# State outputs stored from SyncE's queue between the weight loads instead of near the end

## The chip, the cores and the metric

The kernel runs as one program on all 8 cores of a Trainium2 chip, four on each die. Every core computes its own share of the tokens with the same weights; nothing is exchanged between cores. The metric is the device time of the slowest core, in microseconds, as a median over executions. A profile is one further execution, recorded by the hardware profiler; its "span" is the time from the first to the last instruction of a core. Engines are named as in the profile: PE (matmul) and PEld (its weight loads), DVE (vector), ACT (scalar), POOL (GpSimd) and SP (SyncE). "SPq" and "ACTq" are the instruction streams of SP and ACT where they do something other than compute, such as issuing a DMA. All DMAs of a core run on the same 16 DMA engines.

## The reference

A two-layer trunk, run for a prompt group (256 positions) and a sample group (8 sequences of 4 positions), all in float32:

```python
# every layer: x += 0.5*SwiGLU(rms(x)); x += Mixer(rms(x)); x += 0.5*SwiGLU(rms(x))
# layer 0: Mixer = convolution heads (31 taps and 3 taps); layer 1: Mixer = causal pooling, windows 2/4/8/16
y = rmsnorm(x, final_norm_g)
return (y_prompt, y_sample,
        new_conv_a_prompt, new_conv_b_prompt, new_pool_prompt,   # last 30 / 2 / 15 rows
        new_conv_a_sample, new_conv_b_sample, new_pool_sample)
```

Besides y, the kernel therefore has to return state: the last rows that went into the two convolutions of layer 0, and the last 15 normalised rows that went into the pooling of layer 1. All of the convolution rows are known when layer 0's mixer is through, the pooling rows when layer 1's mixer begins; neither depends on what comes after.

## The kernel before

Each core holds 76 prompt positions (with their overlap) and 4 sample positions, at most 80 tokens. The weights, 154 MB in all, lie in HBM as one long array `stream` of 128 partitions, in the order in which they are used, and each core reads all of it once. SP alone issues these loads: a first one of 128 x 2048 elements (1 MB), then 70 loads of 128 x 4096 elements (2 MB, called a unit), then 13 pieces of falling size, from 1 MB down to 128 KB (`TAIL_PIECES`). Loads are numbered from 0. They go into a ring of nine units in SBUF (tile `w_sb`, with one spare unit besides). Ahead of load i SP waits for two things: that PE has used what lies in the place (`room(i)`), and that load i - 2 has landed (`landed(i - FLIGHT)`, L425), so that two loads are in flight at any time. The pieces of the tail follow the same rule (L439).

The other engines work behind the loads. PE multiplies a chunk when its load has landed; ACT and DVE do norms, activations and products between the matmuls. The convolutions of layer 0 run on ACT, POOL and DVE around 100 to 165 us. When they are done, POOL packs the rows of both convolution states into tile `taps_sum_sb` (named `states` in the code, L490), which nothing writes after that. Layer 1's mixer builds its normalised rows in `h_c` (L1184), which also stays untouched to the end, as does `hist_c`, the old pooling rows loaded near the start.

The outputs are four arrays: `y` (256 KB), `states` (144 KB), `new_c` (the new pooling rows, two transfers of 64 KB) and `old_c` (the old rows that stay in the state, two transfers of 22 KB). Before, all of them are stored near the end. SP stores `states` after all loads have been issued, once piece 7 of the tail has landed (`STORES_AFTER`, L443 to L445). ACT waits for the same piece and issues the four pooling stores (L651 to L658) between its last two squares: L649, the square of the left three quarters of the last row block, and L660, that of the right quarter, which waits for PE's last matmul. From L660 on, the end is one chain: the square's sum through PE (L947), root (ACT, L605), reciprocal (DVE, L1154), scaling (ACT L665 and DVE L1220), then the two stores of `y` (SP L447, ACT L667) and SP's wait for all seven stores (L448).

Of the kernel before, what the change touches and what calls it, by code (L numbers as in the profile page):

```python
# [28 lines left out]
PROMPT, SEQS, STEP = 256, 8, 4  # L29
D = 1024  # L30
KD = D // P
# [5 lines left out]
HA, HB, HC = TAPS_A - 1, TAPS_B - 1, 15  # L37
# [11 lines left out]
TL = TOKENS - LATE  # L49
B_LATE = LATE - HB  # L50
ROWS = 64
# [23 lines left out]
LATE_FFN_BASE = (A_BASE + A_CHUNKS, A_BASE + A_CHUNKS + LATE_FFN_CHUNKS, C_BASE + 1)  # L75
# [51 lines left out]
KEPT_A, KEPT_B, KEPT_C = FULL - HA, FULL - B_LATE - HB, TL - 32  # L127
# [16 lines left out]
def chunk_cols(c):  # L144

    if KF <= c < A_BASE:
        return DOWN // 2
    if c >= LEFT_BASE:
        return 4 * (LEFT if c < RIGHT_BASE else RIGHT)
    for base in LATE_FFN_BASE:  # L150
        if base + 2 * KD <= c < base + len(ROUNDS) * KD:
            return 4 * ROUNDS[2]
    return PAIR


CHUNK_AT = [sum(chunk_cols(c) for c in range(n)) for n in range(CHUNKS + 1)]
# [32 lines left out]
TAIL = LOAD_AT.index(TAIL_BEGIN)  # L189
TAIL_PIECES = (2048, 2048, 1536, 1024, 1536, 1024, 768, 768, 512, 256, 256, 256, 256)  # L190
TAIL_AT = [TAIL_BEGIN + sum(TAIL_PIECES[:n]) for n in range(len(TAIL_PIECES) + 1)]
STORES_AFTER = len(TAIL_PIECES) - 6
assert TAIL_AT[-1] == END and {*LOAD_AT[TAIL:]} <= {*TAIL_AT}
FLIGHT = 2
GAP = P
# [3 lines left out]
def load_of(column):  # L199

    return sum(at <= column for at in LOAD_AT) - 1


def loads_begun_by(c):

    return [i for i in range(LOADS) if load_of(CHUNK_AT[c] - 1) < i <= load_of(CHUNK_AT[c + 1] - 1)]


def used_for(unit):

    i = next(i for i in range(LOADS) if i != SPARE_LOAD and PLAN[i][1] <= unit < PLAN[i][1] + PLAN[i][2])
    end = PAIR if i == 0 else LOAD_AT[i] + (unit + 1 - PLAN[i][1]) * UNIT
    return next(c for c in range(CHUNKS) if CHUNK_AT[c + 1] >= end) + 1
# [8 lines left out]
def place(column):  # L222

    i = load_of(column)
    unit = RING if i == SPARE_LOAD else PLAN[i][1] % RING
    return unit * UNIT + column - LOAD_AT[i]


def build(nc, a):
    ctx = ExitStack()  # L230
    with ctx:
        def sb(name, shape):
            return ctx.enter_context(nc.sbuf_tensor(f"{name}_sb", shape, F32))

        def sem(name):
            return ctx.enter_context(nc.semaphore(name))
# [28 lines left out]
        states = taps_sum[:, :, :, :].rearrange("p n b t -> p (n b t)")[:, 0:STATES]  # L265
# [31 lines left out]
        hist_c = sb("hist_c", [P, HALF])  # L297
        h_c = sb("h_c", [P, HALF])
# [46 lines left out]
        hist_c_landed = sem("hist_c_landed")  # L345
# [6 lines left out]
        tail_landed = [sem(f"tail_landed{i}") for i in range(len(TAIL_AT) - 1)]  # L352
# [47 lines left out]
        h_ready = sem("h_ready")  # L400
# [3 lines left out]
        states_packed = sem("states_packed")  # L404
        stored = sem("stored")
# [5 lines left out]
        @block.sync  # L411
        def _(sp):
            def fetch(lo, hi):

                at = place(lo)
                return sp.dma_start(w[:, at:at + hi - lo], a["stream"][:, lo:hi])  # L416

            def room(i):

                column, unit, n = PLAN[i]  # L420
                if i != SPARE_LOAD and unit + n > RING:
                    sp.wait_ge(w_used, used_for(unit + n - 1 - RING))

            def landed(i):
                sp.wait_ge(w_landed[i % LANDINGS], 16 * (i // LANDINGS + 1))  # L425

            for i in range(TAIL):
                room(i)
                if i >= FLIGHT:
                    landed(i - FLIGHT)  # L430
                fetch(LOAD_AT[i], LOAD_AT[i + 1]).then_inc(w_landed[i % LANDINGS], 16)
            for part in range(len(TAIL_AT) - 1):
                lo = TAIL_AT[part]
                if lo in LOAD_AT:
                    room(load_of(lo))
                ahead = lo - (FLIGHT - 1) * UNIT
                pieces = sum(end <= ahead for end in TAIL_AT[1:])
                if pieces:
                    sp.wait_ge(tail_landed[pieces - 1], 16)  # L439
                else:  # L440
                    landed(load_of(ahead) - 1)
                fetch(lo, TAIL_AT[part + 1]).then_inc(tail_landed[part], 16)
            sp.wait_ge(tail_landed[STORES_AFTER], 16)  # L443
            sp.wait_ge(states_packed, 2)
            sp.dma_start(a["states"], states).then_inc(stored, 16)  # L445
            sp.wait_ge(y_second, 1)
            sp.dma_start(a["y"][:, Y_COLS[1]], y[:, Y_COLS[1]]).then_inc(stored, 16)  # L447
            sp.wait_ge(stored, 16 * 7)  # L448
# [45 lines left out]
        def _(act):  # L494
# [136 lines left out]
            def mixer_c():  # L631
# [16 lines left out]
            act.wait_ge(w_used, RIGHT_BASE)  # L648
            act.activation(squares2[:, 0:LEFT], bank(LEFT_BANK, LEFT), ACT.Square,  # L649
                           accum_out=square_sum[:, 0:1]).then_inc(squared2, 1)  # L650
            act.wait_ge(tail_landed[STORES_AFTER], 16)  # L651
            act.wait_ge(h_ready, 1)
            for h in range(2):
                rows_c = slice(h * ROWS + KEPT_C, h * ROWS + TL)
                act.dma_start(a["new_c"][h], h_c[rows_c, :]).then_inc(stored, 16)
            act.wait_ge(hist_c_landed, 32)
            for h in range(2):
                act.dma_start(a["old_c"][h], hist_c[h * ROWS + STEP:h * ROWS + HC, :]).then_inc(stored, 16)  # L658
            act.wait_ge(w_used, CHUNKS)  # L659
            act.activation(squares2[:, LEFT:HALF], bank(RIGHT_BANK, RIGHT), ACT.Square,  # L660
                           accum_out=square_sum[:, 1:2]).then_inc(squared2, 1)
# [723 lines left out]
```

## Time and profile before

| what | us |
|---|---|
| median of 3 runs | 468.92 (468.65 to 468.96) |
| profiled execution, own time | 466.76 |
| its span on the slowest core (core 1) | 465.0 |
| spans of the 8 cores | 463.4 to 465.0 |
| PE busy / PEld busy | 364.2 / 185.3 |
| DVE / ACT / POOL busy | 62.1 / 68.5 / 15.9 |
| moved by DMA | 155.81 MB, mean 335 GB/s |

In the profile a line such as "L936 PE MATMUL psum<-w_sb,hidden_room_sb" names the line of the kernel, the engine, the operation, and the tile written with the tiles read. "DMA share" is the mean busy share of the core's 16 DMA engines in a stretch of time: 1.00 means that all sixteen carried packets all the time, so that share times length is DMA engine time, per engine. q1 is the DMA queue of SP, q10 that of ACT. The profiled execution is 2.16 us shorter than the median of the runs; 1.76 us of its time lie outside the span.

### The profile page before, as it was taken

To read this page: it belongs to the slowest core of one execution; us is meant where nothing else is said; L and a number is where in the kernel's file an instruction comes from. 1 tells how busy PE (TensorE), PEld (TensorE's weight loads), DVE (VectorE), ACT (ScalarE), POOL (GpSimd) and SP (SyncE) were. 2 spreads that over 40 slices of the span, in tenths; PEclk is the share of its full clock that TensorE was granted. 3 is DMA by queue.
4 is the path that set the end of the run, shared out by engine and by line. 5 is a ranking of instruction groups with operands and counts; after the bars stand their busy time and mean duration, and the time that the engine had idled before them with its cause. 6 is when DMAs were issued, how large, how long until landed. Compare 5 with 4: busy or idle time off the path is not lost.

```text
span 465.0 us, 5981 instructions; the slowest of 8 cores (463.4 to 465.0 us)
## 1 busy us (share of the span) xinstructions
PE 364.2 (78%) x2346; PEld 185.3 (40%) x2346; DVE 62.1 (13%) x199; ACT 68.5 (15%) x187; POOL 15.9 (3%) x28
## 2 busy tenths in 40 slices
PE   0998998999996689987786756657776697576885
PEld 0932236899992343322222221223222432133334
DVE  0300101110158930000000100000000310000001
ACT  2200001200185351111110100000200121000200
POOL 1000000000024400000000000000000000000000
PEclk9999999999997899999988999998989799999999
DMA  8999999999999999999999999999999999999995
GB/s 216 325 342 348 339 344 344 339 337 345 341 345 339 350 341 347 333 345 344 348 338 352 335 350 341 338 344 344 344 347 344 341 345 345 347 342 342 342 329 180
DMA packets 13059, 155.81 MB, mean 335 GB/s; under 512 B 1516, under 2 KB 2540, under 8 KB 3688
## 3 DMA queue, kind: packets, MB, share of 16 engines
q1 hardware_dynamic: 12384, 154.46, 97.0%
q10 hardware_dynamic: 648, 0.98, 0.7%
q8 instruction: 19, 0.31, 0.2%
q14 instruction: 8, 0.07, 0.0%
HBM read 154.85 MB, written 0.59 MB: 334 GB/s over the span
## 4 chain that ended last, share of the span: by engine, by line
DMA 98%; issue 1%; SPq 1%; PE 0%; ACT 0%; DVE 0%; ACTq 0%; DVEq 0%
DMA w_sb<-stream 98%; SPq L416 0%; PE psum L936 0%; SPq L425 0%; ACT w_sb L665 0%; ACT x_room_sb L660 0%; PE psum L947 0%; ACT rms_sb L605 0%; DVE r_sb L1154 0%; SPq L439 0%; DVEq L1153 0%; ACTq L664 0%; ACTq L604 0%; ACTq L659 0%
## 5 line engine op out<-in xcount | busy, mean ns | idle before, releaser
L776 PE MATMUL psum<-w_sb,norm_room_sb 128*64 128x512 f32 (+2 forms) x640 | 140.2, 583 | 45.6 <-DMA w_sb<-stream 40.0
L776 PEld LDWEIGHTS psum<-w_sb,norm_room_sb 128*64 128x64 f32 x640 | 49.1, 143 | 127.5 <-issue 122.9
L776 PE MATMUL psum<-w_sb,hidden_room_sb 128*64 128x512 f32 x176 | 45.6, 660 | 15.3 <-DMA w_sb<-stream 15.2
L721 PE MATMUL psum<-w_sb,norm_room_sb 128*32 128x512 f32 (+1 forms) x576 | 53.5, 522 | 4.7 <-DMA w_sb<-stream 4.7
L748 PE MATMUL psum<-hidden_room_sb,w_sb 128*128 128x96 f32 x352 | 39.7, 275 | 0.0
L748 PEld LDWEIGHTS psum<-hidden_room_sb,w_sb 128*128 128x128 f32 x352 | 39.5, 192 | 0.4 <-issue 0.4
L721 PEld LDWEIGHTS psum<-w_sb,norm_room_sb 128*32 128x32 f32 x576 | 20.4, 110 | 36.5 <-issue 33.9
L776 PEld LDWEIGHTS psum<-w_sb,hidden_room_sb 128*64 128x64 f32 x176 | 14.7, 150 | 44.2 <-issue 43.9
L1171 DVE SCALAR_TENSOR_TENSOR w_sb<-psum,r_sb,norm_room_sb 128x512 f32<-128x512 f32 (+1 forms) x9 | 6.4, 706 | 159.1 <-PE psum L776 122.0
L936 PE MATMUL psum<-w_sb,hidden_room_sb 128*64 128x128 f32 (+2 forms) x182 | 22.1, 378 | 5.2 <-DMA w_sb<-stream 5.2
L696 PE MATMUL psum<-x_room_sb,w_sb 128*128 128x96 f32 x96 | 13.1, 300 | 11.2 <-DVE x_room_sb L996 11.2
L1109 DVE SCALAR_TENSOR_TENSOR taps_sum_sb<-ext_a_sb,par_sb,taps_sum_sb 128x80 f32<-128x80 f32 x58 | 19.5, 406 | 0.2 <-DVE taps_sum_sb L1109 0.2
L623 ACT ACTIVATE norm_room_sb<-psum,r_sb 128x512 f32<-128x512 f32 (+1 forms) x9 | 5.9, 652 | 90.2 <-PE psum L776 90.2
L936 PEld LDWEIGHTS psum<-w_sb,hidden_room_sb 128*64 128x64 f32 x182 | 12.5, 137 | 14.7 <-issue 12.0
L696 PEld LDWEIGHTS psum<-x_room_sb,w_sb 128*128 128x128 f32 x96 | 12.7, 215 | 11.1 <-issue 11.1
L502 ACT ACT_TABLE_LOAD x13 | 16.7, 1283 | 2.7 <-POOL eps_sb L458 2.4
L473 POOL TENSOR_TENSOR hidden_room_sb<-hidden_room_sb 128x640 f32<-128x640 f32 (+3 forms) x10 | 11.9, 1190 | 113.5 <-ACT hidden_room_sb L584 112.7
L584 ACT ACTIVATE hidden_room_sb<-ext_a_sb,par_sb 128x80 f32<-128x80 f32 x60 | 15.5, 348 | 0.0
L627 ACT ACTIVATE hidden_room_sb<-psum 128x512 f32<-128x512 f32 (+1 forms) x9 | 5.1, 562 | 55.0 <-PE psum L862 55.0
L600 ACT ACTIVATE x_room_sb<-x_room_sb 128x256 f32<-128x256 f32 x8 | 3.3, 409 | 57.0 <-DVE x_room_sb L1177 48.8
L696 PE MATMUL psum<-norm_room_sb,w_sb 128*128 128x96 f32 x96 | 11.0, 276 | 0.0
L696 PEld LDWEIGHTS psum<-norm_room_sb,w_sb 128*128 128x128 f32 x96 | 10.8, 192 | 0.2 <-issue 0.2
(113 smaller groups left out, 139.6 us busy)
## 6 DMA issues: line engine op xcount, KB each, us to landing
w_sb<-stream SPq DMA_DIRECT2D x70, 2048.0 KB, 12.2
w_sb<-stream SPq DMA_DIRECT2D x3, 1024.0 KB, 9.4
w_sb<-stream SPq DMA_DIRECT2D x2, 768.0 KB, 9.1
w_sb<-stream SPq DMA_DIRECT2D x2, 512.0 KB, 8.9
w_sb<-stream SPq DMA_DIRECT2D x2, 384.0 KB, 8.3
w_sb<-stream SPq DMA_DIRECT2D x4, 128.0 KB, 6.9
x_gains_sb<-x_gains ACTq DMA_DIRECT2D x1, 404.0 KB, 9.6
w_sb<-stream SPq DMA_DIRECT2D x1, 256.0 KB, 7.0
```

The source lines that it names most:

```text
L473: pool.tensor_tensor(taps, taps, tap_products[:, buffer, first:first + count, :], ALU.add).then_inc(taps_added, 1)
L502: act.activation(primed[:, :], eps[:, :], func).then_inc(prime_done, 1)
L584: ins = act.activation(dst, src, ACT.Copy, scale=tap)
L623: act.activation(acted2[:, q % 2, 0:width], pair_bank(q, 0, width), ACT.Silu, scale=r2[:, 0:1]).then_inc(acted2_ready, 1)
L627: act.activation(hidden_t[:, tiles, :].rearrange("p j t -> p (j t)"), bank(TURN_BANK[t], width), ACT.Copy, scale=0.5).then_inc(hidden_t_re ...
L696: mm = pe.matmul(pair_bank(q, g), tile(c, g * KD + k), tokens[:, k, :], start=k == 0, stop=k == KD - 1)
L721: mm = pe.matmul(psum[s * GROUP:(s + 1) * GROUP, EARLY_BANK[t] + g, 0:2 * width], xn[:, k, g * GROUP:(g + 1) * GROUP], weights(c, at + 2 * ...
L748: mm = pe.matmul(out_bank(m), tile(c, k), hidden[:, kk, :], start=kk == 0, stop=kk == KF - 1)
L776: mm = pe.matmul(psum[half_rows(h), b, 0:rhs[h].shape[-1]], lhs[h], rhs[h], start=start, stop=stop)
L936: mm = pe.matmul(psum[half_rows(h), b, first - lo:end - lo], hidden_t[:, j, half_rows(s)], w[:, place(first):place(end - 1) + 1], start=False,
L1109: ins = dve.scalar_tensor_tensor(out=acc, in0=src, scalar=tap, in1=acc, op0=ALU.mult, op1=ALU.add)
L1171: dve.scalar_tensor_tensor(out=hidden2[:, q % 2, 0:width], in0=pair_bank(q, 1, width), scalar=r2[:, 0:1], in1=acted2[:, q % 2, 0:width], o ...
```

## The change

SP issues all state stores itself, between loads. Directly behind load 40 it waits for the packed convolution rows and stores `states`; directly behind load 65 it waits for `h_c` and `hist_c` and stores the two halves of `new_c` and of `old_c`. At the end only `y` is stored. The waits and stores at the end, on SP and on ACT, are gone. The final wait still counts seven stores.

```diff
-STORES_AFTER = len(TAIL_PIECES) - 6
...
+CONV_STATES_BEHIND = load_of(CHUNK_AT[LATE_FFN_BASE[1]])
+POOL_STATES_BEHIND = load_of(CHUNK_AT[LATE_FFN_BASE[2] + 2 * KD])
...
                 fetch(LOAD_AT[i], LOAD_AT[i + 1]).then_inc(w_landed[i % LANDINGS], 16)
+                if i == CONV_STATES_BEHIND:
+                    sp.wait_ge(states_packed, 2)
+                    sp.dma_start(a["states"], states).then_inc(stored, 16)
+                if i == POOL_STATES_BEHIND:
+                    sp.wait_ge(h_ready, 1)
+                    sp.wait_ge(hist_c_landed, 32)
+                    for h in range(2):
+                        rows_c = slice(h * ROWS + KEPT_C, h * ROWS + TL)
+                        sp.dma_start(a["new_c"][h], h_c[rows_c, :]).then_inc(stored, 16)
+                        sp.dma_start(a["old_c"][h], hist_c[h * ROWS + STEP:h * ROWS + HC, :]).then_inc(stored, 16)
...
-            sp.wait_ge(tail_landed[STORES_AFTER], 16)
-            sp.wait_ge(states_packed, 2)
-            sp.dma_start(a["states"], states).then_inc(stored, 16)
             sp.wait_ge(y_second, 1)
...
-            act.wait_ge(tail_landed[STORES_AFTER], 16)
-            act.wait_ge(h_ready, 1)
-            for h in range(2):
-                rows_c = slice(h * ROWS + KEPT_C, h * ROWS + TL)
-                act.dma_start(a["new_c"][h], h_c[rows_c, :]).then_inc(stored, 16)
-            act.wait_ge(hist_c_landed, 32)
-            for h in range(2):
-                act.dma_start(a["old_c"][h], hist_c[h * ROWS + STEP:h * ROWS + HC, :]).then_inc(stored, 16)
             act.wait_ge(w_used, CHUNKS)
```

SP's instructions in the middle and at the end, before; `x70` is the row of the 2 MB loads, the rows below it are the pieces of the tail:

```order
L416 DMA w_sb<-stream 128x4096 x70
L416 DMA w_sb<-stream 128x2048 x2
L416 DMA w_sb<-stream 128x1536
L416 DMA w_sb<-stream 128x1024
L416 DMA w_sb<-stream 128x1536
L416 DMA w_sb<-stream 128x1024
L416 DMA w_sb<-stream 128x768 x2
L416 DMA w_sb<-stream 128x512
L416 DMA w_sb<-stream 128x256 x4
L445 DMA states<-taps_sum_sb 128x288
L447 DMA y<-w_sb 128x320
```

And the same stretch of SP now:

```order
L419 DMA w_sb<-stream 128x4096 x40
L437 DMA states<-taps_sum_sb 128x288
L419 DMA w_sb<-stream 128x4096 x25
L443 DMA new_c<-h_c_sb 32x512
L444 DMA old_c<-hist_c_sb 11x512
L443 DMA new_c<-h_c_sb 32x512
L444 DMA old_c<-hist_c_sb 11x512
L419 DMA w_sb<-stream 128x4096 x5
L419 DMA w_sb<-stream 128x2048 x2
```

The run of 70 loads is cut in two places, with one store in the first gap and four in the second; the pieces of the tail follow as before, and then `y` alone.

ACT's last instructions before, from the square of the left three quarters to the store of `y`:

```order
L649 ACTIVATE x_room_sb,square_sum_sb<-psum 128x384
L655 DMA new_c<-h_c_sb 32x512 x2
L658 DMA old_c<-hist_c_sb 11x512 x2
L660 ACTIVATE x_room_sb,square_sum_sb<-psum 128x128
L605 ACTIVATE rms_sb<-psum,eps_sb 128x1
L665 ACTIVATE w_sb<-hidden_room_sb,r_sb 128x192
L667 DMA y<-w_sb 128x192
```

And now:

```order
L659 ACTIVATE x_room_sb,square_sum_sb<-psum 128x384
L662 ACTIVATE x_room_sb,square_sum_sb<-psum 128x128
L615 ACTIVATE rms_sb<-psum,eps_sb 128x1
L667 ACTIVATE w_sb<-hidden_room_sb,r_sb 128x192
L669 DMA y<-w_sb 128x192
```

The four issues between the two squares are gone from ACT.

## Rows read from the trace of the kernel before

**Rows 1.** The spans of all cores, with the granted TensorE clock.
```profile
core 0: 463.4 us, clock 0.947
core 1: 465.0 us, clock 0.958
core 2: 464.9 us, clock 0.934
...
core 6: 464.7 us, clock 0.947
```

**Rows 2.** Share of the span, chain that ended last (slowest core), by engine.
```profile
DMA 98%; issue 1%; SPq 1%; PE 0%; ACT 0%; DVE 0%; ACTq 0%; DVEq 0%
```

**Rows 3.** SP's own waits, core 1: us in total, times, longest us.
```profile
SPq L425 <- DMA w_sb<-stream: 405.8, 71, 8.6
...
SPq L448 <- DMA y<-w_sb: 1.8, 1, 1.8
```

**Rows 4.** Busy time by stretch, core 1; last three columns PEclk, DMA share, GB/s.
```profile
100.00:200.00 100.00, 90.21 (x600) 59.47 (x600) 35.91 (x120) 31.93 (x101) 13.73 (x16) 0.95 1.00 342
200.00:300.00 100.00, 73.02 (x315) 24.63 (x311) 3.79 (x8) 9.58 (x18) 0.00 (x0) 0.97 1.00 344
300.00:400.00 100.00, 72.12 (x329) 28.98 (x331) 7.83 (x18) 9.54 (x21) 0.00 (x0) 0.93 0.99 344
```

**Rows 5.** SP's issues from the start, up to 246 us and up to 398.2 us.
```profile
1.06 244.82 SPq L416 DMA_DIRECT2D w_sb<-stream  x41
...
1.06 397.09 SPq L416 DMA_DIRECT2D w_sb<-stream  x66
```

**Rows 6.** The instructions that finish the stored rows, by line.
```profile
L490 POOL COPY taps_sum_sb<-ext_b_sb x1: 352/352/352, 162.7 to 162.7; 128x32 f32<-128x32 f32 x1
...
L1184 DVE TENSOR_SCALAR h_c_sb<-hidden_room_sb,r_sb x1: 487/487/487, 362.4 to 362.4; 128x512 f32<-128x512 f32 x1
```

**Rows 7.** SP's waits from 240 to 260 us, and from 390 to 412 us.
```profile
SPq L425 <- DMA w_sb<-stream: 17.3, 3, 5.9
...
SPq L425 <- DMA w_sb<-stream: 22.3, 4, 6.7
```

**Rows 8.** DMA by queue, 457 to 461.5 us, core 1; packets, MB, share of 16 engines.
```profile
q1 hardware_dynamic: 466, 0.44, 30.4%
q10 hardware_dynamic: 140, 0.18, 14.1%
...
states<-taps_sum_sb SPq DMA_DIRECT2D x1, 144.0 KB
new_c<-h_c_sb ACTq DMA_DIRECT2D x2, 64.0 KB
old_c<-hist_c_sb ACTq DMA_DIRECT2D x2, 22.0 KB
```

**Rows 9.** DMA by queue, 462.5 to 466 us, core 1: the stores of y alone.
```profile
DMA packets 288, 0.26 MB, mean 75 GB/s; under 512 B 32, under 2 KB 288, under 8 KB 288
...
q1 hardware_dynamic: 144, 0.16, 13.3%
q10 hardware_dynamic: 144, 0.10, 8.9%
```

**Rows 10.** Busy time at the end, core 1; last three columns PEclk, DMA share, GB/s.
```profile
456.00:457.00 1.00, 1.00 (x18) 0.98 (x19) 0.00 (x0) 0.00 (x0) 0.00 (x0) 1.00 1.00 342
457.00:458.00 1.00, 1.00 (x20) 0.87 (x17) 0.00 (x0) 0.00 (x0) 0.00 (x0) 1.00 0.75 257
458.00:459.00 1.00, 1.00 (x20) 0.86 (x16) 0.00 (x0) 0.00 (x0) 0.00 (x0) 1.00 0.78 227
459.00:460.00 1.00, 0.41 (x7) 0.23 (x5) 0.00 (x0) 0.00 (x0) 0.00 (x0) 1.00 0.38 116
```

**Rows 11.** Instructions in order of time, core 1, at the end.
```profile
457.32 1.50 ACTq L655 DMA_DIRECT2D new_c<-h_c_sb  x2
...
459.19 0.77 ACTq L658 DMA_DIRECT2D old_c<-hist_c_sb  x2
...
459.70 0.76 PE L936 MATMUL psum<-w_sb,hidden_room_sb 128*64 128x128 f32 x8 [0.59 <-DMA w_sb<-stream]
```

**Rows 12.** The same at the end of core 2.
```profile
458.26 1.86 PE L936 MATMUL psum<-w_sb,hidden_room_sb 128*64 128x128 f32 x25
...
459.65 0.70 ACTq L658 DMA_DIRECT2D old_c<-hist_c_sb  x2
460.46 0.28 ACT L660 ACTIVATE x_room_sb<-psum 128x128 f32<-128x128 f32 x1 [6.57 <-PE psum L936]
```

**Rows 13.** The same at the end of core 6.
```profile
456.30 3.88 PE L936 MATMUL psum<-w_sb,hidden_room_sb 128*64 128x128 f32 x56
...
459.00 0.70 ACTq L658 DMA_DIRECT2D old_c<-hist_c_sb  x2
460.27 0.28 ACT L660 ACTIVATE x_room_sb<-psum 128x128 f32<-128x128 f32 x1 [6.35 <-PE psum L936]
```

## The prediction, made before the result was known

> **What bounds the kernel now.** I read the spans of all cores first. They lie within 1.6 us, and three of them within 0.3 us at the slow end: cores 1, 2 and 6 [rows 1]. So a gain on one core alone is cut off by the next one, and a loss that every core has passes in full.
>
> Next the chain of waits: 98% of it is the DMA of the weight stream [rows 2]. SP spends 405.8 us of the span waiting for a load to land before it issues the next [rows 3]. The question is then whether the DMA engines themselves are full or merely paced by SP. The view by stretches answers it: from 100 to 400 us their share is 1.00, 1.00 and 0.99, at 342 to 344 GB/s [rows 4], while PE is busy 72 to 90 of 100 us. Two loads are in flight, so the engines always have the next load queued. They are full; every byte added in there moves everything behind it.
>
> At the end this is different. From 456 to 457 us the share is 1.00, then 0.75, 0.78 and 0.38 in the next three slices, with the stores already in them [rows 10]. The stores of the kernel before are in a stretch where the DMA engines have room.
>
> **The change, part by part.**
>
> *The new waits on SP cost nothing.* `states` is issued behind the 41st load (number 40), after 1.06 + 244.82 = 245.9 us; POOL packed the rows at 162.7 + 0.35 = 163.1 us. The four others are issued behind the 66th load, after 398.2 us; `h_c` was written at 362.4 + 0.5 = 362.9 us [rows 5, 6]. The margins are 83 and 35 us. `hist_c` is read by PE before the mixer of layer 1, so it is long there.
>
> *The new issues on SP cost nothing.* On ACT the two `new_c` issues took 1.50 us and the two `old_c` issues 0.77 us [rows 11]. Queued behind them on SP is load 66, and SP waited there up to 6.7 us for a landing; at load 40 the one new issue has up to 5.9 us of such waiting to lie in [rows 7]. 2.3 us fit into 6.7. If that cover were gone, load 66 would still be issued with load 65 in flight, about 6 us of work for the engines.
>
> *The moved bytes cost DMA engine time in mid-stream.* I price them by the engine time that their packets took at the end. Pooling rows: q10 carried them alone between 457 and 461.5 us, 14.1% of 4.5 us = 0.63 us for 0.18 MB [rows 8]. States: 144 KB, nearest row the stores of y, which are the same kind of transfer from all 128 partitions: 13.3% + 8.9% of 3.5 us = 0.78 us for 0.26 MB, that is 337 GB/s [rows 9]; 0.147 MB at this rate is 0.44 us. Sum 0.63 + 0.44 = 1.07 us. By bytes alone at the rate of the stream, (0.147 + 0.18) MB at 344 GB/s = 0.95 us [rows 4], the two nearly agree. The trace of before shows no write beside the full stream. Lower bound: the engines overlap the writes with the reads of the loads or put them into their idle hundredth, 0 us. Upper bound: the queue stands still at both places until the store is acknowledged. SP waited 1.8 us for y after its issue [rows 3], of which 0.78 us was engine time, so about 1.0 us of standing at each place: 1.07 + 2.0 = 3.1 us. I take 1.07 us, because two prices from rows give it, and it falls on every core in full.
>
> *What the end gets back.* Three cores set this.
> - Core 1: the last piece landed late, and PE stood 0.59 us ahead of its last 8 matmuls [rows 11]. ACT's stores were in the same engines as the last pieces at that time. With all of that gone at most 0.59 us comes back.
> - Core 2: PE was through at 458.26 + 1.86 = 460.12 us, but ACT finished issuing `old_c` at 459.65 + 0.70 = 460.35 us and began L660 at 460.46 us [rows 12]. On core 6, where ACT was free, L660 began 0.09 us after PE [rows 13]. So 460.46 - 460.21 = 0.25 us comes back.
> - Core 6: PE ran its 56 matmuls from 456.30 to 460.18 us, with its last landing wait before any store was issued, and L660 followed at once [rows 13]. Nothing comes back.
>
> After that the three stand at 464.4 or more, 464.65 and 464.7 us, and the slowest is core 6: 465.0 - 464.7 = 0.3 us of gain. Its bounds are 0 (another core is slow for another reason) and 0.6 us (all cores gain as core 1).
>
> *The stores of y* are unchanged: the other stores were out of the engines by 461.5 us and y starts after 462.6 us [rows 8, 9].
>
> Sum: +1.07 - 0.3 = +0.77 us. Profiled: 466.76 + 0.77 = 467.5 us. The median of the runs shown is 2.16 us above the profiled execution and I add the same difference to it: 468.92 + 0.77 = 469.7 us. Throughout, 0.2% (0.94 us) is about what a measurement of this kernel can tell from no change, so this forecast counts as the same, on the slow side.
>
> **The rivals.**
>
> *A. The stores are free in mid-stream.* A store reads SBUF and writes HBM, a load the reverse; if an engine works at both at once, the 1.07 us vanish and only the 0.3 us gained remain: 468.6 us. For it: the share in rows 4 is a count of packets in flight and does not say that both sides are busy. Against it: where stores and pieces mixed, from 457 to 459 us, the rate fell to 257 and 227 GB/s instead of rising above the 342 before [rows 10]. Decided by whether loads 41 and 42 land later.
>
> *B. The queue stands behind each store (the slower side).* SP's stores go into the queue of the loads (q1), and the loads behind them might not proceed until the write to HBM is acknowledged. Price 1.0 us at load 40 and at load 65 on top of the bytes: +3.07 - 0.3 = +2.8 us, 471.7 us. For it: the 1.8 us from the end of y's issue until SP was released, more than twice y's engine time. Against it: at the end the two `old_c` transfers followed the two `new_c` in one queue (q10), and all four together were done within the 4.5 us of rows 8. It decides when the landing after a store is over 1 us later than the bytes explain; one third of the full price would already be a slowdown that can be measured.
>
> The Trainium skill ("DMA: Bandwidth & Descriptors", section on the anatomy of one DMA) says that the semaphore update waits until the write has been confirmed in its target, and that this "can cause a surprisingly long delay especially when the write target is HBM". The wait of 1.8 us in rows 3 agrees for the issuer of the store; no row shows whether a load behind it in the queue waits too. If it does, this page speaks for rival B and 471.7 us; by the main case it delays only the store's own semaphore, which nobody needs before the end, and the sum stays at 469.7 us.
>
> *C. The end gains much more.* The stores of all eight cores leave the last 3 us, and the last pieces land at the full rate. From 457 us on the engines had some 0.75 + 0.78 + 0.38 = 1.9 us of engine time to do [rows 10], of which the stores were 1.07. But PE has its matmuls to do whatever lands: on core 6 they alone give 460.18 us. To be faster by 0.94 us, the end would have to give back 2 us, where core 6 shows none to give. What speaks for it is only that the landing of the pieces before 457 us might differ too.
>
> **How the numbers follow.** Main case 0.73, its own range +0.3 to +1.3 us (engine time 0.95 to 1.3, gain 0 to 0.6), so 469.2 to 470.2 us; a little over a fifth of it lies beyond 0.94 us. Rival A 0.13 (468.4 to 469.0). Rival B 0.11, 470 to 472. Rival C 0.03. Slower: 0.73 x 0.23 + 0.11 x 0.95 = 0.27. Faster: rival C and a tail of A, 0.04. Same: 0.69. The range holds the main case and the nearer parts of A and B: 468.7 to 470.5 us.
>
> **What would show it right or wrong.** Right: the share stays at 0.99 or 1.00 around 246 and 398 us; load 42 and all later ones are issued about 0.4 us later and those behind load 66 about 1.1 us later in all; ACT's L660 begins about 0.09 us after PE's last matmul on every core; DMA share between 457 and 461 us (shifted) is lower by the stores; the slowest core spends its last 4 us in PE's matmuls. Wrong: a dip of the share behind either place (B), unchanged issue times behind them (A), or an end that is shorter from the landing of piece 7 by more than 0.6 us (C). A wait of SP for POOL or DVE at either place would overturn the first step.

## The result, and the profile after

The changed kernel is slower by half a per cent. Its median over 5 runs is 470.45 us (470.33 to 471.73), that of the kernel before, in runs beside it, 468.65 us (468.27 to 468.96). The ratio is 1.0049, 95% interval [1.0036, 1.0061], or +2.3 us (1.7 to 2.9); the medians differ by 1.8 us. The forecast was +0.77 us and "the same"; +0.77 lies below the interval. The median of 470.45 us is just inside the forecast range of 468.7 to 470.5 us, but above the 469.2 to 470.2 us of the main case; only the part of the range that was kept for rival B reaches it.

The profiled execution after took 470.33 us, 3.57 us more than the one before. That overstates the change, since the profiled execution before was a quick one (466.76 us against a median of 468.65); so what follows reads places and durations in the profile, and takes differences of whole times from the timed runs.

The spans of all cores after answer to [rows 1]:

```profile
core 0: 468.5 us, clock 0.941
core 1: 467.9 us, clock 0.938
core 2: 466.8 us, clock 0.943
core 3: 468.5 us, clock 0.937
...
core 7: 466.0 us, clock 0.945
```

SP's instructions in order of time around load 40 and load 65 (start, us):

```profile
245.68 0.33 SPq L419 DMA_DIRECT2D w_sb<-stream  x1
246.10 0.38 SPq L437 DMA_DIRECT2D states<-taps_sum_sb  x1
251.66 0.33 SPq L419 DMA_DIRECT2D w_sb<-stream  x1
...
399.12 0.33 SPq L419 DMA_DIRECT2D w_sb<-stream  x1
399.60 0.36 SPq L443 DMA_DIRECT2D new_c<-h_c_sb  x1
400.01 0.43 SPq L444 DMA_DIRECT2D old_c<-hist_c_sb  x1
400.49 0.36 SPq L443 DMA_DIRECT2D new_c<-h_c_sb  x1
400.89 0.38 SPq L444 DMA_DIRECT2D old_c<-hist_c_sb  x1
405.96 0.37 SPq L419 DMA_DIRECT2D w_sb<-stream  x1
```

The stores are issued at once behind their loads, with no wait for POOL or DVE, and the next load is issued 5 us later, when SP has seen a landing. So far as forecast.

The stretches of core 0 after, which answer to [rows 4] (last three columns: PE clock, DMA share, GB/s):

```profile
200.00:300.00 100.00, 75.84 (x311) 25.55 (x309) 3.80 (x8) 9.58 (x18) 0.00 (x0) 0.92 1.00 344
300.00:400.00 100.00, 73.72 (x329) 29.35 (x327) 7.83 (x18) 9.55 (x21) 0.00 (x0) 0.91 0.99 342
```

The DMA engines are as full as before, and no dip of the share gives away what the stores cost. The issue times of the loads do. The table has the time from the issue of load 40 to that of load 45, and from load 65 to load 70, each as a mean over the eight cores of one traced execution. Four of the experiments told below are taken in, so that three kernels with each group of stores stand against three without it.

| stretch | with the stores behind its first load | without them | difference |
|---|---|---|---|
| load 40 to 45 (`states`) | after 31.04, ACT padded 31.31, convolution states alone 31.58 | before 30.43, pooling rows alone 30.59, no state stored 30.34 | +0.86 us |
| load 65 to 70 (pooling rows) | after 31.66, ACT padded 31.89, pooling rows alone 31.69 | before 30.46, convolution states alone 30.76, no state stored 30.80 | +1.07 us |

By the spread over cores and kernels each difference is uncertain by about 0.3 us. From load 44 to load 64, where no store is near in any of the six, the two groups of the first row differ by 0.04 us. So the stores delay the stream right behind them, by about 1.9 us in all.

The packet records of the same six traces show what the delay is made of. A store's own packets are short: 128 of 51 to 54 ns for `states` and 86 of 84 ns for the pooling rows, 0.41 and 0.45 us of each of the 16 engines. But the 16 KB packets of the loads become slower. In the first stretch, from just behind the store on (load 41 to 46), they take 772 ns on average with the store and 762 ns without; in the second (load 66 to 71) 776 and 762 ns. Five loads are 40 such packets per engine, so this is another 0.40 and 0.56 us per engine. Own time and slower loads make 0.81 and 1.01 us, close to the 0.86 and 1.07 us of the table.

At the end, one piece of the chain has grown on every core. In order of time (start, us, what), core 0 after:

```profile
463.94 0.14 issue
464.08 0.57 PE psum L949 x2
464.65 0.02 issue
464.67 0.02 ACTq L614
464.69 0.34 issue
465.02 0.27 ACT rms_sb L615
```

and the same place of core 1 before:

```profile
461.08 0.37 PE psum L947 x2
461.44 0.02 issue
461.46 0.02 ACTq L604
461.48 0.04 issue
461.53 0.27 ACT rms_sb L605
```

Between its wait (L614, before L604) and the root, ACT stands 0.34 us instead of 0.04, waiting for nothing that the profile shows. This is so on all eight cores after, and on none before. The two matmuls of L949 took 0.57 us on core 0 only; on the other seven they took 0.37 us, as before.

### The profile page after: what moved, and what is told of

It reads as the page before. It is cut to its first block, busy times and chain, and to the rows that moved or that the text cites. A ratio compares the mean times of both kernels' runs of the same rounds, so it can differ in the third digit from the quotient of the medians.

```text
span 468.5 us, 5979 instructions; the slowest of 8 cores (466.0 to 468.5 us)
## 1 busy us (share of the span) xinstructions
PE 370.0 (79%) x2346; PEld 186.8 (40%) x2346; DVE 62.1 (13%) x199; ACT 68.6 (15%) x187; POOL 15.9 (3%) x28
## 4 chain that ended last, share of the span: by engine, by line
DMA 98%; issue 1%; SPq 1%; ACT 0%; PE 0%; DVE 0%; ACTq 0%; DVEq 0%
DMA w_sb<-stream 98%; SPq L419 0%; SPq L428 0%; ACT w_sb L667 0%; PE psum L938 0%; ACT x_room_sb L662 0%; PE psum L949 0%; ACT rms_sb L615 0%; DVE r_sb L1156 0%; SPq L452 0%; DVEq L1155 0%; ACTq L666 0%; ACTq L614 0%; ACTq L661 0%
## 5 line engine op out<-in xcount | busy, mean ns | idle before, releaser
L778 PE MATMUL psum<-w_sb,norm_room_sb 128*64 128x512 f32 (+2 forms) x640 | 143.8, 595 | 43.2 <-DMA w_sb<-stream 37.6
L723 PE MATMUL psum<-w_sb,norm_room_sb 128*32 128x512 f32 (+1 forms) x576 | 54.6, 533 | 3.7 <-DMA w_sb<-stream 3.7
```

What stands on the lines that cost most here:

```text
L723: mm = pe.matmul(psum[s * GROUP:(s + 1) * GROUP, EARLY_BANK[t] + g, 0:2 * width], xn[:, k, g * GROUP:(g + 1) * GROUP], weights(c, at + 2 * ...
L778: mm = pe.matmul(psum[half_rows(h), b, 0:rhs[h].shape[-1]], lhs[h], rhs[h], start=start, stop=stop)
```

## The experiments

**The convolution states alone in mid-stream.** The store of `states` sits behind load 40; the four pooling stores stay on ACT at the end.

```diff
+                if i == CONV_STATES_BEHIND:
+                    sp.wait_ge(states_packed, 2)
+                    sp.dma_start(a["states"], states).then_inc(stored, 16)
```

> Only the convolution states (144 KB) are stored behind load 40; the pooling stores stay on ACT at the end as before, so ACT's program is that of before. Theory 1, bytes: +0.4 us against before (0.41 us engine time in the profile of the changed kernel), nothing at the end. Theory 2, the queue stands behind a store: +0.8 to +1.4 us.

Measured: 472.23 against 471.09 us, ratio 1.0018 [1.0003, 1.0034], +0.85 us (0.1 to 1.6). By its centre this is twice the bytes' price, by its interval it is not settled.

**The pooling rows alone in mid-stream.** The four stores sit behind load 65; `states` is stored at the end by SP.

```diff
+                if i == POOL_STATES_BEHIND:
+                    ... (the four stores of the change)
+            sp.wait_ge(tail_landed[STORES_AFTER], 16)
+            sp.wait_ge(states_packed, 2)
+            sp.dma_start(a["states"], states).then_inc(stored, 16)
```

> Only the pooling rows (four stores, 172 KB) are stored behind load 65; the convolution states stay at the end on SP. ACT's program is shortened as in the changed kernel. Theory 1, bytes and code: 0.45 us engine time + 0.3 us stall of ACT - up to 0.3 us gained at the end = +0.4 to +0.8 us. Theory 2, the queue stands behind each of four stores: +1.5 us or more.

Measured: 472.79 us, against the same 471.09, ratio 1.0028 [1.0016, 1.0040], +1.3 us (0.75 to 1.9), between the two theories. The two halves add up to +2.2 us, the whole change being +2.3 in its own comparison. ACT's 0.34 us is here too, on all eight cores, as the chain of core 2 shows:

```profile
467.46 0.02 ACTq L615
467.48 0.34 issue
467.82 0.27 ACT rms_sb L616
```

**ACT's program padded.** The changed kernel with seven fulfilled waits where ACT's seven instructions (three waits, four stores) had stood.

```diff
+            for _ in range(7):
+                act.wait_ge(h_ready, 1)
             act.wait_ge(w_used, CHUNKS)
```

> The changed kernel with seven waits (long fulfilled) added on ACT between its two last squares, where the seven instructions of the moved stores stood, so that what follows has the place in ACT's program that it had before. Theory 1, code loading: in the profile of the changed kernel ACT stands 0.34 us between its wait and the root L615 on every core, 0.05 us before the change, with an instruction transfer of q14 next to it; with the padding the 0.34 goes back to 0.05 and the time is about 0.3 us below the changed kernel (+1.5 to +2.0 against before instead of +1.8 to +2.3). Theory 2, the rest of the end is slower for another reason: 0.34 stays and the time is that of the changed kernel.

Measured: 472.93 us, against the same 471.09, ratio 1.0033 [1.0020, 1.0046], +1.55 us (0.9 to 2.2). The time alone can't tell this from the changed kernel's +2.3, but the chain can; core 0:

```profile
467.06 0.02 ACTq L614
467.08 0.04 issue
467.12 0.27 ACT rms_sb L615
```

The 0.34 is gone from the chain, on all eight cores, though nothing but the place of the instruction in ACT's program has changed. So the pause belongs to a place in the program, not to what stands there. The traces of all twelve kernels agree: counting the instructions of ACT that a trace records, a pause of 0.32 to 0.34 us stands ahead of number 316, on every core. In the changed kernel number 316 is the root. In the padded one it is one of the seven waits, issued beside the left square, where nobody waits for ACT. With eight stores from ACT (below), whose program is longer, it is at L628, far ahead of the end. In the kernel before it is L656, between ACT's stores; core 2:

```profile
458.06 1.21 ACTq L655
459.27 0.34 issue
459.61 0.02 ACTq L656
...
459.99 0.37 ACTq L658
...
460.46 0.38 ACT x_room_sb L660 x2
```

On six of the eight cores there it cost nothing, as PE was still at work when ACT was through with its stores. On core 2 it did cost: PE was through at 460.12 us, and L660 began 0.34 us behind it instead of 0.09 (0.14 us behind it on core 5). The 0.25 us that the prediction took for the price of ACT's issues is less than the pause among them; without the pause ACT would have been in time. The change took seven instructions out ahead of the pause and pushed it into the chain that ends the kernel on every core: 0.34 - 0.04 = 0.30 us.

That the cause is the loading of ACT's code was argued and is not shown. A small transfer of the instruction queue q14 stands near the pause in both kernels, but it begins 0.6 to 0.9 us behind the pause's end, so it is not what ACT waits for there.

**No state stored at all.** `states`, `new_c` and `old_c` are left out here; only y is stored. ACT is padded with the seven waits, so that its program has the old length.

```diff
-            sp.wait_ge(tail_landed[STORES_AFTER], 16)
-            sp.wait_ge(states_packed, 2)
-            sp.dma_start(a["states"], states).then_inc(stored, 16)
...
-            sp.wait_ge(stored, 16 * 7)
+            sp.wait_ge(stored, 16 * 2)
...
-            (ACT's wait for the tail and its four stores)
+            for _ in range(7):
+                act.wait_ge(h_ready, 1)
```

> No state is stored at all (states, new_c and old_c are left out; only y is stored), ACT padded with seven waits. It shows what the stores at the end cost before. The prediction had 0.3 us for it: -0.3 us against before. Theory 1 of the end, the stores there were wholly hidden: 0.0. Theory 2, they did delay the last pieces: -0.6 us or more.

Measured: 471.10 against 471.09 us, ratio 0.9996 [0.9984, 1.0009], -0.2 us (-0.8 to +0.4). All the stores together cost the kernel before no time that could be measured, and at most 0.8 us. A late last piece is there without any store as well; core 5 of this kernel:

```profile
460.93 1.35 PE L930 MATMUL psum<-w_sb,hidden_room_sb 128*64 128x128 f32 x20
463.11 1.44 PE L930 MATMUL psum<-w_sb,hidden_room_sb 128*64 128x128 f32 x16 [0.84 <-DMA w_sb<-stream]
```

PE's wait of 0.59 us on core 1 [rows 11], which the prediction gave to the stores, has its like of 0.84 us where there are none. By this run, another way to place the stores could win at most the same 0.8 us.

**Eight further stores from SP.** To get the price of one store in mid-stream out of the noise, the kernel before with eight more stores of the same 144 KB into a scratch array.

```diff
+AT_LOADS = (42, 45, 48, 51, 54, 57, 60, 63)
...
+                if i in AT_LOADS:
+                    sp.wait_ge(states_packed, 2)
+                    sp.dma_start(scratch[AT_LOADS.index(i)], states).then_inc(extra, 16)
```

> The kernel before with eight further stores of the 144 KB of convolution states into a scratch array, from SP, one behind each of the loads 42, 45, ... 63. Nothing else changes. 8 x 0.147 MB = 1.18 MB are 3.4 us at the stream's 344 GB/s. Theory 1, bytes: +3.4 us. Theory 2, a store in mid-stream costs twice its bytes (in the runs so far the issue times of the loads moved by about 0.9 us behind the one store at load 40): +7 to +8 us. Rival B in full, 1 us of standing each: +11 us.

Measured: 483.32 against 476.61 us (a slower chip, with its own runs of before; the next three experiments are from the same chip and go against the same 476.61), ratio 1.0145 [1.0126, 1.0164], +6.9 us (6.0 to 7.8). One store costs 0.86 us (0.75 to 0.98), where its bytes at the stream's rate are 0.43.

**Eight loads of the same size.** Before each load but the first, SP also waits for the small load before it, which was issued 19 us earlier and took about 12 us to land.

```diff
+                if i in AT_LOADS:
+                    n = AT_LOADS.index(i)
+                    if n:
+                        sp.wait_ge(extra, 16 * n)
+                    sp.dma_start(room_x[:, :], a["stream"][:, n * STATES:(n + 1) * STATES]).then_inc(extra, 16)
```

> The same as the eight further stores, but with loads of the same 144 KB (128 rows of 1152 bytes) from the stream into a spare tile at the same eight places. If any small DMA in the stream costs double, as much as the stores; if it is the write to HBM that costs, these cost only their bytes, +3.4 us.

Measured: 480.71 us, ratio 1.0092 [1.0076, 1.0109], +4.4 us (3.6 to 5.2), 0.55 us each. A small store costs clearly more than a load: the intervals do not meet. That a small load costs a little more than its bytes fits its own packets, 128 of 67 ns, which are 0.54 us per engine; those of a store are 51 ns, 0.41 us.

**Eight stores from ACT's queue.** They lie at other places, between 217 and 452 us on core 0, where the stream is full too.

```diff
+                    if q > 0:
+                        act.wait_ge(states_packed, 2)
+                        act.dma_start(scratch[q - 1], states).then_inc(extra, 16)
```

> Eight further stores of the same 144 KB, issued from ACT (queue q10) behind its copies of the hidden rows between 210 and 430 us. Theory 2a, the queue of the loads stands behind a store: from q10 the stores cost only their bytes, +3.4 us. Theory 2b, the write itself costs, whatever queue: +7 to +8 us as from SP. ACT's program is longer, so its code is loaded at other places (up to 0.3 us either way).

Measured: 483.31 us, ratio 1.0140 [1.0123, 1.0158], +6.7 us (5.9 to 7.5), the same as from SP. The price does not come from standing in the queue of the loads (q1); ACT's queue q10 holds none.

**The same bytes in sixteen stores.**

```diff
+                    for h in range(2):
+                        cols = slice(h * STATES // 2, (h + 1) * STATES // 2)
+                        sp.dma_start(scratch[AT_LOADS.index(i)][:, cols], states[:, cols]).then_inc(extra, 16)
```

> The same bytes at the same eight places as in the eight further stores, but each cut into two DMAs of 128 rows of 576 bytes. Theory 2, price per DMA (its completion holds the queue): twice the excess over the bytes, so +11 us where eight stores cost +7. Price per byte written: the same as the eight stores. Price per packet (each row is one): bytes plus twice the per-packet part.

Measured: 484.27 us, ratio 1.0157 [1.0142, 1.0173], +7.5 us (6.8 to 8.2). Twice the DMAs and twice the packets add 0.6 us, which the noise allows to be nothing; the 4 us that a price per DMA would have added are not there. (The two halves are issued 0.4 us apart, so a wait that both share would not show here; the run from ACT's queue speaks against that one.)

**Half the bytes.** The same eight places, half the columns.

```diff
-                    sp.dma_start(scratch[AT_LOADS.index(i)], states).then_inc(extra, 16)
+                    sp.dma_start(scratch[AT_LOADS.index(i)][:, 0:STATES // 2], states[:, 0:STATES // 2]).then_inc(extra, 16)
```

> Eight further stores at the same places, each of half the columns: 128 rows of 576 bytes, 72 KB. Eight whole stores cost +6.9 us, so 0.86 us each. Theory 2c, a price per byte written of twice the stream's: +3.4 us. Theory 2d, the bytes at the stream's price (0.21 us each) and a fixed price of 0.43 us per store: +5.1 us.

Measured: 480.28 against 476.22 us (a third chip, with its own runs of before), ratio 1.0085 [1.0066, 1.0105], +4.0 us (3.1 to 5.0), which is 0.51 us each. It lies between the two theories; its interval holds the +3.4 of a pure price per byte and ends just short of the +5.1 of the fixed one. From 0.51 for half and 0.86 for the whole, a line gives 0.70 us for the bytes of one store and 0.16 us fixed; it is loose, but most of the price goes with the bytes.

**Eight copies within SBUF.**

```diff
+                    sp.wait_ge(states_packed, 2)
...
+                    sp.dma_start(room_x[:, :], states).then_inc(extra, 16)
```

> Eight copies of the same 144 KB at the same places, but from SBUF to a spare SBUF tile, so that neither side is HBM. Engine time alone binds the stream: +3.4 us, as by the bytes. HBM binds it and the engines have room that their busy share hides: clearly less, 0 to +2 us. If a DMA that reads SBUF is what costs double, as much as the stores: +6.9 us.

Measured: 480.38 us, against the same 476.22, ratio 1.0081 [1.0050, 1.0111], +3.9 us (2.4 to 5.3), 0.48 us each (0.30 to 0.66), which holds the bytes' price of 0.43 and lies below the stores' 0.86. Reading SBUF by DMA is not what costs. And since these copies touch no HBM, yet delay the stream by about their own packets' time (128 of 51 ns, 0.41 us per engine), the DMA engines have no room in mid-stream.

What this does to the stream is seen in one and the same stretch of three of these kernels, all from one chip: eight stores from SP (core 3), eight loads (core 6), eight stores from ACT (core 7), with the columns as above:

```profile
255.00:390.00 135.00, 94.12 (x379) 34.99 (x377) 9.43 (x22) 10.48 (x25) 0.00 (x0) 0.87 1.00 330
```
```profile
255.00:390.00 135.00, 96.23 (x382) 36.39 (x382) 9.43 (x22) 10.46 (x25) 0.00 (x0) 0.85 1.00 334
```
```profile
255.00:390.00 135.00, 94.87 (x395) 36.78 (x393) 9.34 (x22) 10.48 (x25) 0.00 (x0) 0.89 0.99 334
```

The DMA share reads 1.00, 1.00 and 0.99, whatever is mixed in, but the rate is 330 GB/s with seven stores of SP in the stretch and 334 with seven loads (334 with only three of ACT's stores). These are single cores; as means over all eight the rates are 332.7, 335.3 and 334.9 GB/s. The packet records say it more directly. In the same stretch, over all eight cores, a 16 KB packet of the stream takes 773 ns among small loads, 786 ns among SP's stores and 778 ns with ACT's three. An engine counts as busy for as long as its packet takes, so the share stays the same when a write makes the packets slower.

## Why the prediction was wrong, step by step

- **The waits and issues on SP.** Right. No wait was added in effect, and the four issues took 1.7 us together, from 399.60 to 401.27 us, ahead of a wait of SP that went on to 405.96 us.
- **The bound.** Right: the stream is the bound and a delay in it passes in full. The copies within SBUF confirm it, and so do the issue times behind loads 40 and 65.
- **The cost of the moved bytes.** This is the step that failed. The term was 0.44 + 0.63 = 1.07 us, priced as the time that the stores' own packets take in the engines, from packets at the end, where the stream runs dry [rows 8, 9]. Beside the full stream a store of 144 KB costs 0.86 us, not 0.44. At the same price per byte the 172 KB of pooling rows are 0.86 x 176 / 147 = 1.03 us, not 0.63 (an estimate; the run with them alone gave +1.3, of which 0.3 is ACT's pause). Together 1.9 us. The issue times of the loads give the same without the estimate: 0.86 + 1.07 = 1.93 us. The own time of the stores' packets was not set too low; in mid-stream it is 0.41 + 0.45 = 0.86 us, even less than 1.07. What the term put at nothing is that the loads around a store become slower, 0.40 + 0.56 = 0.96 us. That the price by bytes came out near the first one (0.95 us) was no second proof, as both leave this out.
- **What the end gets back.** 0.3 us was forecast. Without any store the kernel is 0.2 us faster, -0.4 to +0.8: this holds 0.3 as well as nothing. The part of it that rested on core 1, PE's wait for the last piece, is not borne out, since such a wait is there without stores too. The part on core 2 was right in what it forecast, and wrong in its cause: the lateness came from the pause of 0.34 us among ACT's issues. After the change the last square begins 0.09 to 0.10 us behind PE on all eight cores, as on core 7, where PE's last matmul ends at 461.12 and L662 starts at 461.22 us:

```profile
457.24 3.88 PE L938 MATMUL psum<-w_sb,hidden_room_sb 128*64 128x128 f32 x56
461.22 0.28 ACT L662 ACTIVATE x_room_sb<-psum 128x128 f32<-128x128 f32 x1 [6.46 <-PE psum L938]
```

- **A step that was missing.** Taking instructions out of ACT was costed at a gain only. It moved a pause of 0.34 us from a place where only cores 2 and 5 waited for it into the last chain of every core: +0.3 us, as much as the end was meant to give back.

The sum with what was measured: 0.86 + 1.03 + 0.30 - 0.2 = +2.0 us, inside the measured 1.7 to 2.9; the -0.2 could also be 0.

- **The rivals.** A, free stores, is out. B, a queue that stands behind each store, named the right side and a price of 2.8 us that was near the measured 2.3, but its mechanism is refuted: from the other queue the stores cost the same, and twice as many DMAs for the same bytes cost 0.6 us more, not 4. That its figure came near is luck. The wait of SP for the stores of y is 1.8 us after as before:

```profile
SPq L458 <- DMA y<-w_sb: 1.8, 1, 1.8
```

The rule of the Trainium skill weighed there ("DMA: Bandwidth & Descriptors", on the anatomy of one DMA: the semaphore waits for the confirmed write) describes this wait of the issuer; the stores cost as much from a queue without loads, so these runs show no load held behind a store. C, a much shorter end, is out.

- **The test that was named.** The prediction said that an unchanged share near 1.00 would show it right. The share did stay, and the forecast was wrong: it can't tell an engine that moves bytes fast from one that moves them slowly. The other sign named, loads behind load 40 about 0.4 us later and those behind load 66 about 1.1 us later in all, would have told: they are 0.86 and 1.93 us later.

Why a write slows the loads is open. It is not the queue, the number of DMAs, or the reading of SBUF; what remains is the writing to HBM, on this core's side or by way of other cores that read at the same time, and these runs do not part the two, as all eight cores always wrote together.

## What to carry to other kernels

In a kernel bound by a full stream of loads, a store is not hidden by being early: it is charged to the stream, here at about twice its bytes, while in the last microseconds, when the stream runs dry and the computation has still to finish, it cost nothing that could be measured here. Look for where the rate falls, and put the stores there. The busy share of DMA engines and the time of a transfer's own packets do not price it; add eight of it and time the kernel, or compare the issue times of the loads right behind it. And when instructions are taken out, compare the "issue" pauses of the last chain: one may have moved into it.

## What was not expected of the hardware

- A store to HBM beside a full load stream on all eight cores costs 0.86 us per 144 KB; a load of the same shape costs 0.55, a copy within SBUF 0.48, the bytes at 344 GB/s 0.43. About half of the store's price is its own packets; the rest is that the 16 KB packets of the five loads behind it take 772 instead of 762 ns.
- ACT pauses 0.32 to 0.34 us ahead of the 316th instruction that the trace records of it, in all twelve kernels, whatever instruction stands there; seven padding instructions moved it off the last chain in all eight cores.
- The last piece of the stream can land long after the others, with or without stores in the way. On core 0 after, PE idles from 460.92 to 462.06 us for it, with the share of the 16 engines at 0.18 and then 0.08, about one engine at work (last three columns: PE clock, DMA share, GB/s):

```profile
459.00:460.00 1.00, 1.00 (x20) 0.80 (x17) 0.00 (x0) 0.00 (x0) 0.00 (x0) 1.00 0.82 276
460.00:461.00 1.00, 0.92 (x16) 0.64 (x12) 0.00 (x0) 0.00 (x0) 0.00 (x0) 1.00 0.18 59
461.00:462.00 1.00, 0.00 (x0) 0.00 (x0) 0.00 (x0) 0.00 (x0) 0.00 (x0) 1.00 0.08 18
```

What holds that one engine back was not tested.
